# The Gelu branch's input product in four pairs of output tiles, seven block products a pair, block sums on GpSimd

## The chip, the cores and the metric

The kernel runs on one core of one Trainium2 chip, in one launch. The metric is the device time of that launch in microseconds. Everything is 32-bit floating point.

## The reference

Two blocks follow each other on a sequence of 512 tokens with 1024 features. The first block has two layers; each is a mixer and an FFN behind a norm that a conditioning vector scales and shifts. The mixer of the first layer is the recurrent one, and the change lies in its first line:

```python
def recurrent_mixer(h, w_y, b_y, w_in, b_in, conv_w, conv_b, w_a, b_a, w_x, b_x, lam, w_out, b_out):
    gate_branch = jax.nn.gelu(jnp.einsum("bsd,dw->bsw", h, w_y) + b_y)
    xr = jnp.einsum("bsd,dw->bsw", h, w_in) + b_in
    xr = causal_depthwise_conv(xr, conv_w, conv_b)
    xr = rg_lru(xr, w_a, b_a, w_x, b_x, lam)
    return jnp.einsum("bsw,wd->bsd", xr * gate_branch, w_out) + b_out
```

h is 512 x 1024, and w_y, w_in and w_out are 1024 x 1024. After this mixer comes the FFN of the first layer (1024 to 4096 and back), the second layer (a pooling mixer, an FFN), and the second block: two layers of attention and a mixture of 16 experts.

## The kernel before

The kernel is one program written out by hand for each engine: TensorE (pe), VectorE (dve), ScalarE (act), GpSimd (pool) and the DMA queue of SyncE (sp) each run their own list in order, and wait on counting semaphores of each other. Nothing is reordered but by the hand that wrote the list. Features lie on the 128 partitions, in eight tiles of 128 (c, or k for the inner dimension); the 512 tokens lie along the free axis. hT is the normed input, xT the residual.

The recurrent mixer of layer 0 stands on TensorE as follows. x_in(c) makes the eight tiles of h w_in. For each of four halves h = 0 to 3, gates(2h) and gates(2h+1) make the two gate products of two tiles; x_in of later tiles lies between. y(c) makes a tile of h w_y: eight chunks of the inner dimension with 512 columns (tokens), into PSUM bank c % 2. One matmul call leaves two instructions in the trace. y(0) stands in front of the last two gates, y(1) to y(7) behind them, and then comes the output product wo, whose first four tiles run over k in step with z_done, the finished products of scan and gate.

For a y tile ScalarE does gelu_in (Identity with bias from PSUM to gelu_b, then Square) and gelu_tanh; VectorE does gelu_arg (two operations of 128x512) and gelu_out (two more, the second one makes the tile of z in gate_v). Between them VectorE does scan(c) for each tile, after ScalarE's square root of that tile. All square roots stand together on ScalarE, behind the last gates. Eight adds on xT for the bias of the output product stand behind tile 3.

GpSimd before does nothing but issue DMAs in this stage. Its loop over 80 pieces of w_mod (128 x 1024, three buffers mod_in) issues piece i when VectorE has used piece i - 3. VectorE's mod_piece(i) multiplies a piece by the conditioning vector and adds it up: pieces 0 to 13 beside the convolution, 14 to 23 beside the output product, and from 24 on one for each tile of the FFN's first product (ffn_first, TensorE line 2205; VectorE lines 1260 and 1261, then mod_piece(24 + i)). In the FFN, TensorE starts tile i when VectorE has given u_free for tile i - 2. Ahead of piece index 16 GpSimd issues second_tables(): 40 small DMAs of gains, router weights and other vectors of the second block, and 16 of the bias tables.

The weights of the first block go through four slots of 2 MB (RING1, RING1_SLOT) on SyncE's queue; the two halves of w_y lie in slots 3 and 0, and are loaded from 59.68 us on.

Of the kernel before, what the change touches and what calls it, by code (L numbers as in the profile page):

```python
# [18 lines left out]
P = 128  # L19
# [72 lines left out]
def program(nc, a, out):  # L92
    with ExitStack() as ctx:
# [210 lines left out]
        U_BASE, MIX_BASE, WS_BASE, WS2_BASE, T_BASE1, T2_BASE = (0, 48), (0, 96), (0, 44), (32, 76), (0, 13), (4, 17)  # L304
# [8 lines left out]
        WO_BANK = (2, 3, 4, 5, 0, 1)  # L313
        MOD_AT = {(0, 11): 5, (0, 19): 6, (0, 22): 7, (0, 26): 8, (0, 30): 9}
# [13 lines left out]
        QSB_BASE, TC_BASE, WSC_BASE = 14, 25, 92  # L328
# [57 lines left out]
        def _(sp):  # L386
# [6 lines left out]
            def consumed(key):  # L393
# [8 lines left out]
                if kind == "y":  # L402
                    return "y_ps", 4 * key[1] + 4
# [133 lines left out]
        def _(act):  # L537
# [84 lines left out]
            def gelu_in(c):  # L622

                act.wait_ge(sm["y_ps"], c + 1)
                A(gelu_b[:, c, :], ps[:, c % 2, :], ACT.Identity, bias=vA[:, c + 32:c + 33]).then_inc(sm["y_sb"], 1)
                act.wait_ge(sm["y_sb"], c + 1)
# [12 lines left out]
            for h in range(4):  # L639
                if h < 3:  # L640
                    x_in(2 * h + 2)
                    x_in(2 * h + 3)
                else:
                    gelu_in(0)
# [314 lines left out]
        def _(dve):  # L959
# [167 lines left out]

            def gelu_arg(c):

                t, g = tmp[c % 2], gelu_b[:, c, :]  # L1130
                dve.wait_ge(sm["y_act"], max(2 * c, 1))
# [3 lines left out]
            def gelu_out(c):  # L1135

                g = gelu_b[:, c, :]
                dve.wait_ge(sm["y_act"], min(2 * c + 3, 2 * KC))
# [9 lines left out]
            for h in range(4):  # L1148
# [5 lines left out]
                elif h == 3:  # L1154
                    gelu_arg(0)
                for c in (2 * h, 2 * h + 1):
                    gated(c)
# [211 lines left out]
            def first_block(p):  # L1369

                dve.wait_ge(sm["q_sb"], 2 * p + 1)
# [8 lines left out]
            def lower_right(p):  # L1380

                dve.wait_ge(sm["q_sb"], 2 * p + 2)
# [30 lines left out]
            dve.wait_ge(sm["q_sb"], 2)  # L1413
# [1696 lines left out]
```

## Time and profile before

| | us |
|---|---|
| median of three runs (lowest to highest) | 2545.95 (2545.57 to 2547.84) |
| span of the profiled execution | 2546.6 |
| TensorE busy | 2466.4 (97%) |
| VectorE busy | 1204.1 (47%) |
| ScalarE busy | 473.8 (19%) |
| GpSimd busy, DMA issues included | 141.4 (6%) |

The page gives busy times over the whole span. The stage of the change is a stretch of some 70 us in it, from 100 to 170 us, and it is read by windows and by the order of time on each engine, in us from the start of the span. A row in order of time has its start, the time to the end of the group, engine, line, operation, what it writes and reads, and in brackets the idle time before it and who ended that. Lines are those of the kernel before.

### The profile page before, as it was taken

What the parts mean: (1) busy time and instruction counts of PE and PEld (TensorE: products, weight loads), DVE (VectorE), ACT (ScalarE), POOL (GpSimd) and SP (SyncE); (2) the same over time, 40 slices, a digit from 0 to 9 for tenths busy, and PEclk for the clock granted to TensorE, in tenths of its full rate; (3) what the DMA queues carried; (4) which work ended last, traced back from release to release, by engine and by line L of the source; (5) the groups of instructions that cost most, each with busy time, mean ns of one, the idle gap of its engine ahead of it and who ended that gap; (6) DMA issues with size and microseconds to landing.
All of it is one profiled execution on the core that took longest, in us unless ns stands there. A gap on an engine that the chain in (4) does not pass through costs nothing.

```text
span 2546.6 us, 27195 instructions
## 1 busy us (share of the span) xinstructions
PE 2466.4 (97%) x11011; PEld 1540.6 (60%) x11011; DVE 1204.1 (47%) x2112; ACT 473.8 (19%) x1010; POOL 141.4 (6%) x237
## 2 busy tenths in 40 slices
PE   8999999999999999999999999889999999998899
PEld 4458888888888888776653333333776553333333
DVE  4677898745765644636641212112736641221112
ACT  3432121002222001224610000000224510000000
POOL 1321110000000000001100000000001000000000
PEclk9999999999999999999999999999999999999999
DMA  8635774551334225112259999999321249999998
GB/s 312 215 105 182 265 248 148 157 149 57 130 111 133 67 66 168 65 42 124 72 198 401 427 428 426 428 428 416 115 88 79 110 185 418 427 427 428 427 427 352
DMA packets 187100, 601.81 MB, mean 236 GB/s; under 512 B 8960, under 2 KB 123328, under 8 KB 161632
## 3 DMA queue, kind: packets, MB, share of 16 engines
q1 hardware_dynamic: 169072, 544.59, 55.3%
q0 software_dynamic: 16608, 51.22, 5.9%
q10 hardware_dynamic: 1296, 4.25, 0.4%
q8 instruction: 89, 1.46, 0.2%
q14 instruction: 35, 0.29, 0.0%
HBM read 593.74 MB, written 6.29 MB: 236 GB/s over the span
## 4 chain that ended last, share of the span: by engine, by line
PE 80%; DMA 14%; DVE 4%; SPq 1%; issue 1%; ACT 1%; DVEq 0%; ACTq 0%
DMA arena<-in_w_down 14%; PE ps L2236 11%; PE ps L2842 10%; PE ps L2361 7%; PE ps L2876 7%; PE ps L2247 6%; PE ps L2746 4%; PE ps L2539 4%; PE ps L2205 4%; PE ps L2479 3%; PE ps L2152 2%; PE ps L2272 2%; PE ps L2130 2%; PE ps L2499 2%; PE ps L2887 2%; PE ps L2681 1%
## 5 line engine op out<-in xcount | busy, mean ns | idle before, releaser
L2236 PE MATMUL ps<-arena 128*128 128x256 f32 x1280 | 278.0, 380 | 0.0
L2236 PEld LDWEIGHTS ps<-arena 128*128 128x128 f32 x1280 | 243.1, 190 | 33.2 <-issue 1.1
L2842 PE MATMUL ps<-arena,first 128*64 128x512 f32 x1024 | 231.4, 594 | 12.3 <-DMA arena<-in_w_up 12.3
L2876 PE MATMUL ps<-arena 128*64 128x512 f32 x896 | 210.8, 629 | 23.1 <-DMA arena<-in_w_down 21.7
L2842 PE MATMUL ps<-arena 128*64 128x512 f32 x1024 | 232.1, 595 | 0.5 <-DMA arena<-in_w_up 0.5
L2361 PE MATMUL ps<-arena 128*128 128x256 f32 x896 | 193.8, 379 | 0.1
L2361 PEld LDWEIGHTS ps<-arena 128*128 128x128 f32 x896 | 170.5, 190 | 23.3 <-issue 0.5
L2842 PEld LDWEIGHTS ps<-arena,first 128*64 128x64 f32 x1024 | 73.3, 137 | 161.5 <-issue 136.8
L2876 PEld LDWEIGHTS ps<-arena 128*64 128x64 f32 x896 | 68.0, 145 | 163.1 <-issue 161.3
L2842 PEld LDWEIGHTS ps<-arena 128*64 128x64 f32 x1024 | 73.1, 137 | 138.7 <-issue 130.3
L2247 PE MATMUL ps<-arena 128*128 128x256 f32 x672 | 146.0, 380 | 0.0
L2247 PEld LDWEIGHTS ps<-arena 128*128 128x128 f32 x672 | 127.8, 190 | 17.0
L1987 DVE TENSOR_SCALAR arena<-ps,arena 128x512 f32<-128x512 f32 x32 | 22.7, 747 | 243.6 <-PE ps L2876 218.7
L1963 DVE SCALAR_TENSOR_TENSOR arena<-arena,ps 128x512 f32<-128x512 f32 x32 | 22.0, 687 | 222.4 <-ACT arena L952 222.4
L2746 PE MATMUL ps<-arena 128*128 128x512 f32 x256 | 115.3, 598 | 0.0
L1965 DVE SCALAR_TENSOR_TENSOR arena<-arena,ps 128x512 f32<-128x512 f32 x32 | 22.0, 687 | 196.8 <-PE ps L2842 196.8
L952 ACT ACTIVATE arena<-ps 128x512 f32<-128x512 f32 x32 | 19.1, 597 | 502.1 <-PE ps L2842 502.1
L2205 PE MATMUL ps<-arena 128*128 128x256 f32 x512 | 112.4, 380 | 0.0
L2205 PEld LDWEIGHTS ps<-arena 128*128 128x128 f32 x512 | 97.3, 190 | 13.3 <-issue 0.5
L2887 PE MATMUL ps<-arena 128*128 128x512 f32 x224 | 104.7, 600 | 0.0
L2539 PE MATMUL ps<-arena 128*128 128x256 f32 x448 | 97.4, 379 | 0.0
L1949 DVE TENSOR_TENSOR arena<-ps,arena 128x512 f32<-128x512 f32 x112 | 77.4, 691 | 40.6 <-PE ps L2887 40.5
(489 smaller groups left out, 3283.5 us busy)
## 6 DMA issues: line engine op xcount, KB each, us to landing
arena<-in_w_gate SPq DMA_DIRECT2D x64, 2048.0 KB, 37.7
arena<-in_w_up SPq DMA_DIRECT2D x64, 2048.0 KB, 36.5
arena<-in_w_down SPq DMA_DIRECT2D x54, 2048.0 KB, 35.7
arena<-in_ffn_w SPq DMA_DIRECT2D x24, 2048.0 KB, 9.8
arena<-in_w_mod POOLq DMA_DIRECT2D x80, 512.0 KB, 5.1
arena<-in_ffn_w SPq DMA_DIRECT2D x32, 1024.0 KB, 7.5
arena<-in_w_down SPq DMA_DIRECT2D x16, 1024.0 KB, 37.0
arena<-in_w_in SPq DMA_DIRECT2D x10, 1536.0 KB, 11.6
```

The source lines that it names most:

```text
L1949: V.tensor_tensor(x, ps[:, MO_BANK[n % 4], :], x, add).then_inc(sm["mo_added"], 1)
L2130: ins = mm(ps[:, c % 2, :], w[:, k, P * (c % 4):P * (c % 4) + P], hT[:, k, :], start=(k == 0), stop=(k == KC - 1))
L2205: ins = mm(ps[:, 2 * (i % 2) + k // 4, 0:256], w[:, k, P * (i % 4):P * (i % 4) + P], hT[:, k, 0:256], start=(k % 4 == 0), stop=(k % 4 == 3))
L2236: ins = mm(ps[:, i % 6, 0:256], src[:, k, P * j:P * j + P], x[:, k, :], start=(k == 0), stop=(k == 3))
L2247: ins = mm(ps[:, F2A_BANK[n], 0:256], w[:, f, :], x[:, f, :], start=(f == 0), stop=(f == 15))
L2361: ins = mm(ps[:, bank, 0:256], w[:, f, :], x[:, f, :], start=(f == 0), stop=(f == 15))
L2479: ins = mm(out_ps, hnT[:, k, cols:cols + out_ps.shape[0]], w[:, k, :], start=(k == 0), stop=(k == KC - 1))
L2539: ins = mm(ps[:, bank, 0:256], w[:, k, :], x[:, k, :], start=(k == 0), stop=(k == 3))
L2746: ins = mm(ps[:, OUT_BANK[n], :], mixT(k)[:, P * t:P * t + P], w[:, (k + 2) % 8 % 4, 512 * half:512 * half + 512], start=(k == ks[0]), sto ...
L2842: ins = mm(ps[CAP * half:CAP * half + CAP, bank, :], xsT[q][:, k, CAP * (e % 2):CAP * (e % 2) + CAP], wv[:, k, 512 * half:512 * half + 512 ...
L2876: ins.append(mm(ps[CAP * par:CAP * par + CAP, YE_BANK[half], :], hT2[par][:, k, CAP * q:CAP * q + CAP], w[par][0][:, k, 512 * half:512 * h ...
L2887: mm(ps[:, MO_BANK[n % 4], :], oh[:, P * t:P * t + P], ye[half], start=True, stop=True).then_inc(sm["mo_ps"], 1)
```

## The change

w_y is worked in four pairs p of output tiles. For a pair, the inner dimension is cut in two halves of 512, the two output tiles and the two halves of the tokens make the other cuts, and the 2 x 2 blocks are multiplied by seven products in place of eight, each of four chunks with 256 columns (tokens), into seven PSUM banks' halves (Y_BANK). That takes sums of blocks. GpSimd makes four sums of h once (128x1024 each, the first one in place in hT) and four sums of w_y for each pair (128x512 each, three of them in place in the ring slot), in y_sums(). VectorE puts the products together in y_out(p), seven operations of 128x256 that also add the bias; ScalarE first copies two of the seven products out of PSUM (y_parts). The order on VectorE and ScalarE becomes one by pairs: gelu_arg and gelu_out of two tiles stand together, the scans of tiles 0 to 3 and the eight adds on xT come ahead of y_out(1). y_pair(0) stands where y(0) stood, in front of the last gates.

On GpSimd, y_sums() stands in the loop ahead of piece index 17, and second_tables() goes from index 16 to index 24. Semaphores of later parts get other base values. The slots of w_y are given back after two pairs each.

```diff
-        U_BASE, MIX_BASE, WS_BASE, WS2_BASE, T_BASE1, T2_BASE = (0, 48), (0, 96), (0, 44), (32, 76), (0, 13), (4, 17)
+        U_BASE, MIX_BASE, WS_BASE, WS2_BASE, T_BASE1, T2_BASE = (0, 48), (0, 96), (16, 60), (48, 92), (4, 17), (8, 21)
...
+        Y_BANK = ((0, 1, 6, 4, 5, 0, 1),) + ((6, 2, 3, 4, 5, 0, 1),) * 3
+        def y_bank(p, i):
+            return ps[:, Y_BANK[p][i], 0:256]
+        def y_blocks(p):
+            s, value = ring1_landed(("y", p // 2))
+            w = ring1[s].rearrange("p (k n) -> p k n", k=KC)
+            lo = 256 * (p % 2)
+            return (w[:, i:i + 4, lo + j:lo + j + P] for j in (0, P) for i in (0, 4))
+        y_t2, y_t3 = (at(51424 + 1024 * i, 1024, "p (k n) -> p k n", k=4) for i in range(2))
+        y_t4 = at(50400, 1024, "p (k n) -> p k n", k=4)
+        y_s1 = at(53472, 512, "p (k n) -> p k n", k=4)
...
-            def gelu_in(c):
-                act.wait_ge(sm["y_ps"], c + 1)
-                A(gelu_b[:, c, :], ps[:, c % 2, :], ACT.Identity, bias=vA[:, c + 32:c + 33]).then_inc(sm["y_sb"], 1)
-                act.wait_ge(sm["y_sb"], c + 1)
+            def y_parts(p):
+                for n, (i, part) in enumerate(((0, gelu_b[:, 2 * p, 256:512]), (2, gelu_b[:, 2 * p + 1, 256:512]))):
+                    act.wait_ge(sm["y_ps"], 7 * p + i + 1)
+                    A(part, y_bank(p, i), ACT.Copy).then_inc(sm["q_sb"], 1)
+            def gelu_square(c):
+                act.wait_ge(sm["y_sb"], 4 * (c // 2) + (4, 3)[c % 2])
...
-                    gelu_in(0)
+                    y_parts(0)
+                    gelu_square(0)
+                    gelu_square(1)
...
-            for c in range(1, KC):
-                gelu_in(c)
-                gelu_tanh(c - 1)
-            gelu_tanh(KC - 1)
+            for p in range(4):
+                if p:
+                    y_parts(p)
+                    gelu_square(2 * p)
+                    gelu_square(2 * p + 1)
+                gelu_tanh(2 * p)
+                gelu_tanh(2 * p + 1)
...
+            def y_out(p):
+                def product(i):
+                    dve.wait_ge(sm["y_ps"], 7 * p + i + 1)
+                    return y_bank(p, i)
+                g0, g1 = (gelu_b[:, 2 * p + j, :] for j in range(2))
+                b0, b1 = (vA[:, 32 + 2 * p + j:33 + 2 * p + j] for j in range(2))
+                dve.wait_ge(sm["q_sb"], 2 * p + 1)
+                V.scalar_tensor_tensor(g0[:, 0:256], product(1), b0, g0[:, 256:512], add, add).then_inc(sm["y_sb"], 1)
+                chain(V.tensor_tensor(g0[:, 256:512], g0[:, 256:512], product(4), add))
+                chain(V.tensor_tensor(g1[:, 0:256], g0[:, 256:512], product(3), add))
+                dve.wait_ge(sm["q_sb"], 2 * p + 2)
+                chain(V.tensor_tensor(g0[:, 256:512], g0[:, 256:512], g1[:, 256:512], add))
+                V.scalar_tensor_tensor(g1[:, 256:512], g1[:, 0:256], b1, g1[:, 256:512], add, add).then_inc(sm["y_sb"], 1)
+                V.scalar_tensor_tensor(g1[:, 0:256], g1[:, 0:256], b1, product(5), add, sub).then_inc(sm["y_sb"], 1)
+                V.scalar_tensor_tensor(g0[:, 256:512], product(6), b0, g0[:, 256:512], add, add).then_inc(sm["y_sb"], 1)
...
             scan(0)
-            for c in range(1, KC):
-                scan(c)
-                gelu_out(c - 1)
-                gelu_arg(c)
-                if c == 3:
-                    dve.wait_ge(sm["mod_cols"], vector_value(2))
-                    chain(V.tensor_tensor(small[:, 1, :], modc[:, 16:24], vA[:, 112:120], mul))
-                    for k in range(KC):
-                        chain(V.tensor_scalar(xT[:, k, :], xT[:, k, :], small[:, 1, k:k + 1], None, add))
-            gelu_out(KC - 1)
+            gelu_out(0)
+            scan(1)
+            gelu_out(1)
+            scan(2)
+            scan(3)
+            dve.wait_ge(sm["mod_cols"], vector_value(2))
+            chain(V.tensor_tensor(small[:, 1, :], modc[:, 16:24], vA[:, 112:120], mul))
+            for k in range(KC):
+                chain(V.tensor_scalar(xT[:, k, :], xT[:, k, :], small[:, 1, k:k + 1], None, add))
+            for p in range(1, 4):
+                y_out(p)
+                if p < 3:
+                    scan(2 * p + 2)
+                gelu_arg(2 * p)
+                gelu_arg(2 * p + 1)
+                if p < 3:
+                    scan(2 * p + 3)
+                gelu_out(2 * p)
+                gelu_out(2 * p + 1)
...
-            def y(c):
-                if c % 4 == 0:
-                    landed(("y", c // 4))
-                if c >= 2:
-                    pe.wait_ge(sm["y_sb"], c - 1)
-                else:
-                    pe.wait_ge(sm["xi_sb"], 7 + c)
-                w = ring1[ring1_landed(("y", c // 4))[0]].rearrange("p (k n) -> p k n", k=KC)
-                for k in range(KC):
-                    ins = mm(ps[:, c % 2, :], w[:, k, P * (c % 4):P * (c % 4) + P], hT[:, k, :], start=(k == 0), stop=(k == KC - 1))
-                ins.then_inc(sm["y_ps"], 1)
+            def y_pair(p):
+                a11, a12, a21, a22 = y_blocks(p)
+                landed(("y", p // 2))
+                for i, (w, x, s_n, t_n) in enumerate(((a11, h_b11, 0, 0), (a12, h_b21, 0, 0), (y_s1, h_t1, 1, 1), (a21, y_t3, 2, 3),
+                                                      (a11, y_t2, 3, 2), (a22, y_t4, 0, 4), (a12, h_b22, 4, 0))):
+                    if p > 1:
+                        read, value = (("q_sb", -1), ("y_sb", -3), ("q_sb", 0), ("y_sb", -2), ("y_sb", -2), ("y_sb", -1), ("y_sb", 0))[i]
+                        pe.wait_ge(sm[read], (2 if read == "q_sb" else 4) * p + value)
+                    else:
+                        read, value = ((("xi_sb", 7), ("xi_sb", 8), ("xi_sb", 8), ("gate_act", 10), ("gate_act", 10), ("q_sb", 1), ("y_sb", 1)),
+                                       (("q_sb", 2), ("gate_act", 16), ("gate_act", 16), ("gate_act", 14), ("gate_act", 14), ("y_sb", 3), ("y_sb", 4)))[p][i]
+                        pe.wait_ge(sm[read], value)
+                    if s_n:
+                        pe.wait_ge(sm["ws_ready"], 4 * p + s_n)
+                    if t_n:
+                        pe.wait_ge(sm["t_ready"], t_n)
+                    for k in range(4):
+                        ins = mm(y_bank(p, i), w[:, k, :], x[:, k, :], start=(k == 0), stop=(k == 3))
+                    ins.then_inc(sm["y_ps"], 1)
             for h in range(4):
                 if 1 <= h < 3:
                     x_in(2 * h + 2)
                     x_in(2 * h + 3)
                 elif h == 3:
-                    y(0)
+                    y_pair(0)
+                    pe.wait_ge(sm["y_sb"], 2)
                 gates(2 * h)
                 gates(2 * h + 1)
                 if h == 1:
                     mod_sum(2)
-            for c in range(1, KC):
-                y(c)
+            for p in range(1, 4):
+                y_pair(p)
...
-            pe.wait_ge(sm["gate_act"], 16)
+            pe.wait_ge(sm["q_sb"], 8)
+            pe.wait_ge(sm["y_sb"], 13)
             for k in range(KC):
                 pe.wait_ge(sm["z_done"], k + 1)
                 for n in range(4):
+                    if k == 0 and n == 2:
+                        pe.wait_ge(sm["y_sb"], 14)
                     wo(n, [k])
             landed(("out", 1))
-            pe.wait_ge(sm["y_sb"], 8)
+            pe.wait_ge(sm["y_sb"], 16)
...
+            def y_sums():
+                for p in range(4):
+                    a11, a12, a21, a22 = y_blocks(p)
+                    s, value = ring1_landed(("y", p // 2))
+                    pool.wait_ge(r1_in[s], value)
+                    if p:
+                        pool.wait_ge(sm["y_ps"], 7 * p - 4)
+                    G.tensor_tensor(y_s1, a21, a22, add).then_inc(sm["ws_ready"], 1)
+                    G.tensor_tensor(a21, a11, a21, ALU.subtract).then_inc(sm["ws_ready"], 1)
+                    if p == 0:
+                        pool.wait_ge(sm["xi_ps"], 8)
+                        pool.wait_ge(sm["mod_sum"], 1)
+                        G.tensor_tensor(h_t1, h_t1, h_b11, ALU.subtract).then_inc(sm["t_ready"], 1)
+                        pool.wait_ge(sm["t_ready"], 1)
+                        G.tensor_tensor(y_t2, h_b22, h_t1, ALU.subtract).then_inc(sm["t_ready"], 1)
+                        pool.wait_ge(sm["t_ready"], 2)
+                        G.tensor_tensor(y_t3, y_t2, h_b11, ALU.subtract).then_inc(sm["t_ready"], 1)
+                        G.tensor_tensor(y_t4, y_t2, h_b21, ALU.subtract).then_inc(sm["t_ready"], 1)
+                    pool.wait_ge(sm["ws_ready"], 4 * p + 1)
+                    pool.wait_ge(sm["y_ps"], 7 * p + 1)
+                    G.tensor_tensor(a11, y_s1, a11, ALU.subtract).then_inc(sm["ws_ready"], 1)
+                    pool.wait_ge(sm["ws_ready"], 4 * p + 3)
+                    pool.wait_ge(sm["y_ps"], 7 * p + 2)
+                    G.tensor_tensor(a12, a12, a11, ALU.subtract).then_inc(sm["ws_ready"], 1)
             pool.wait_ge(sm["mrow_ps"], 4)
             for i in range(8 * 10):
                 n, k = divmod(i, KC)
                 l, j = divmod(n + 2, 6)
-                if n == 2 and k == 0:
+                if n == 3 and k == 0:
                     second_tables()
+                if i == 17:
+                    y_sums()
```

## Rows read from the trace of the kernel before

**Rows 1.** Windows: busy us of PE, PEld, DVE, ACT, POOL (x instructions), granted clock, DMA share, GB/s.

```profile
131.00:146.00 15.00, 15.00 (x37) 6.64 (x36) 10.31 (x16) 7.29 (x11) 10.19 (x19) 1.00 0.32 65
```

**Rows 2.** Order of time on TensorE, 100 to 270 us: start, length, line, tiles, count.

```profile
100.91 7.03 PE L2117 MATMUL ps<-arena 128*128 128x512 f32 x16
...
107.77 7.03 PE L2130 MATMUL ps<-arena 128*128 128x512 f32 x16
...
121.50 48.23 PE L2130 MATMUL ps<-arena 128*128 128x512 f32 x112
...
169.57 27.79 PE L2152 MATMUL ps<-arena 128*128 128x256 f32 x128
...
230.07 20.23 PE L2205 MATMUL ps<-arena 128*128 128x256 f32 x93
```

**Rows 3.** Order of time on VectorE, 127 to 151 us; idle time before in brackets.

```profile
127.21 0.69 DVE L1125 TENSOR_TENSOR arena<-arena 128x512 f32<-128x512 f32 x1 [1.36 <-ACT arena L651]
...
129.19 0.69 DVE L1125 TENSOR_TENSOR arena<-arena 128x512 f32<-128x512 f32 x1
...
134.67 0.69 DVE L1139 SCALAR_TENSOR_TENSOR arena<-arena 128x512 f32<-128x512 f32 x1 [3.53 <-ACT arena L634]
...
136.01 0.42 DVE L1132 TENSOR_SCALAR arena<-arena 128x512 f32<-128x512 f32 x1
...
137.07 0.69 DVE L1125 TENSOR_TENSOR arena<-arena 128x512 f32<-128x512 f32 x1
...
146.87 4.14 DVE L1171 TENSOR_SCALAR arena<-arena,first 128x512 f32<-128x512 f32 x8
```

**Rows 4.** Order of time on ScalarE, 126 to 135 us.

```profile
126.39 5.01 ACT L651 ACTIVATE arena<-arena,tiny 128x512 f32<-128x512 f32 x8
...
132.65 1.28 ACT L634 ACT_TABLE_LOAD   x1
...
133.94 0.63 ACT L634 ACTIVATE arena<-arena 128x512 f32<-128x512 f32 x1
```

**Rows 5.** Groups by line and form: busy us, mean ns, idle before and releaser.

```profile
L1179 DVE SCALAR_TENSOR_TENSOR arena<-ps,first,arena 128x256 f32<-128x256 f32 x16 | 7.7, 480 | 17.2 <-PE ps L2152 17.0
...
L1035 DVE TENSOR_TENSOR arena<-arena 128x256 f32<-128x256 f32 x14 | 5.9, 420 | 0.2
...
L3013 POOL TENSOR_TENSOR arena<-arena 128x512 f32<-128x512 f32 x8 | 10.2, 1271 | 52.4 <-ACT arena L887 52.4
...
L2997 POOL TENSOR_SCALAR arena<-arena,const 128x512 f32<-128x512 f32 x6 | 9.4, 1567 | 982.6 <-PE ps L2656 982.6
```

**Rows 6.** Order of time on GpSimd: issues of w_mod pieces 16, 17 and 24.

```profile
94.08 0.53 POOL L2992 DMA_DIRECT2D arena<-in_w_mod  x1 [3.49 <-DVE arena L1023]
...
146.25 0.59 POOL L2992 DMA_DIRECT2D arena<-in_w_mod  x1
...
198.56 0.53 POOL L2992 DMA_DIRECT2D arena<-in_w_mod  x1 [2.00 <-DVE arena L1023]
```

**Rows 7.** Groups of GpSimd's DMA issues with their pauses, 60 to 235 us.

```profile
L2976 POOL DMA_DIRECT2D wr<-in_w_router x4 | 3.0, 760 | 13.2 <-issue 13.2
...
L2953 POOL DMA_DIRECT2D tbl<-in_rpb x16 | 8.9, 562 | 4.8 <-issue 4.8
...
L2962 POOL DMA_DIRECT2D first<-in_norm_ffn x2 | 1.0, 514 | 3.3 <-issue 3.3
```

**Rows 8.** Order of time on VectorE, 230 to 234 us.

```profile
230.19 0.75 DVE L1020 TENSOR_SCALAR arena<-arena,first 128x1024 f32<-128x1024 f32 x1
...
231.30 1.75 DVE L1046 RECIPROCAL arena<-arena 128x256 f32<-128x256 f32 x1
```

**Rows 9.** DMA issues by tile, 50 to 300 us: count, size, median us to landing.

```profile
arena<-in_w_mod POOLq DMA_DIRECT2D x42, 512.0 KB, 4.8
```

**Rows 10.** Order of time on TensorE, 1588 to 1602 us: a wait for w_down.

```profile
1587.77 6.18 PE L2876 MATMUL ps<-arena 128*64 128x512 f32 x28
...
1597.91 4.49 PE L2876 MATMUL ps<-arena 128*64 128x512 f32 x12 [3.96 <-DMA arena<-in_w_down]
```

More of the change, by code:

```diff
@@ L327, in program @@
         PAIR_BANK = (4, 5, 6, 7, 0, 1, 2, 3, 4, 5, 6, 7, 3, 4, 5, 6, 7, 3, 4, 5, 6, 7, 3, 4, 0, 1, 2, 7)
-        QSB_BASE, TC_BASE, WSC_BASE = 14, 25, 92
+        QSB_BASE, TC_BASE, WSC_BASE = 22, 29, 108
         pair_t = [at(20480 + 1024 * i, 1024, "p (k n) -> p k n", k=4) for i in range(4)]
@@ L402, in consumed @@
                 if kind == "y":
-                    return "y_ps", 4 * key[1] + 4
+                    return "y_ps", 14 * key[1] + 14
                 if kind == "out":
@@ L1126, in scan @@
                 chain(V.tensor_tensor_scan(xr[:, c, 0:512], xc[:, c, :], gate_v[:, c, :], 0.0, mul, add))
+            def y_out(p):
[13 more added lines that the diff above has]
+                V.scalar_tensor_tensor(g0[:, 256:512], product(6), b0, g0[:, 256:512], add, add).then_inc(sm["y_sb"], 1)
             def gelu_arg(c):
                 t, g = tmp[c % 2], gelu_b[:, c, :]
-                dve.wait_ge(sm["y_act"], max(2 * c, 1))
+                dve.wait_ge(sm["y_act"], 4 * (c // 2) + 1 + c % 2)
                 chain(V.tensor_scalar(t, t, 0.044715, 1.0, mul, add))
@@ L1137, in gelu_out @@
                 g = gelu_b[:, c, :]
-                dve.wait_ge(sm["y_act"], min(2 * c + 3, 2 * KC))
+                dve.wait_ge(sm["y_act"], 4 * (c // 2) + 3 + c % 2)
                 V.scalar_tensor_tensor(g, tmp[c % 2], 1.0, g, add, mul).then_inc(sm["g_done"], 1)
@@ L1154, in _ @@
                 elif h == 3:
+                    y_out(0)
                     gelu_arg(0)
+                    gelu_arg(1)
                 for c in (2 * h, 2 * h + 1):
@@ L1369, in first_block @@
             def first_block(p):
-                dve.wait_ge(sm["q_sb"], 2 * p + 1)
+                dve.wait_ge(sm["q_sb"], 8 + 2 * p + 1)
                 chain(to_x(p, 0, qa[0]))
@@ L1380, in lower_right @@
             def lower_right(p):
-                dve.wait_ge(sm["q_sb"], 2 * p + 2)
+                dve.wait_ge(sm["q_sb"], 8 + 2 * p + 2)
                 chain(V.tensor_tensor(ua[1], ua[1], qa[1], add))
@@ L1412, in _ @@
             mod_piece(74)
-            dve.wait_ge(sm["q_sb"], 2)
+            dve.wait_ge(sm["q_sb"], 10)
             mod_piece(75)
@@ L1432, in _ @@
             mod_piece(78)
-            dve.wait_ge(sm["q_sb"], 4)
+            dve.wait_ge(sm["q_sb"], 12)
             chain(V.tensor_tensor(ua[0], ua[0], qa[1], add))
@@ L1449, in _ @@
             hidden_sum(7)
-            dve.wait_ge(sm["q_sb"], 6)
+            dve.wait_ge(sm["q_sb"], 14)
             chain(V.tensor_tensor(ua[1], ua[0], made(2, 7), add))
@@ L1551, in _ @@
                 x11, x12, x21, x22 = xT[:, p, 0:256], xT[:, p, 256:], xT[:, p + 4, 0:256], xT[:, p + 4, 256:]
-                dve.wait_ge(sm["q_sb"], 6 + 2 * p + 1)
+                dve.wait_ge(sm["q_sb"], 14 + 2 * p + 1)
                 chain(V.scalar_tensor_tensor(x11, q_s[0], gate[0], x11, mul, add))
@@ L1556, in _ @@
                 dve.wait_ge(sm["f2_ps"], done + 6)
-                dve.wait_ge(sm["q_sb"], 6 + 2 * p + 2)
+                dve.wait_ge(sm["q_sb"], 14 + 2 * p + 2)
                 chain(V.tensor_tensor(u_s[0], q_s[0], ps[:, 4, 0:256], add))
@@ L2290, in _ @@
             layer_product(0, 3, ws0[4], u_b22)
-            pe.wait_ge(sm["q_sb"], 1)
+            pe.wait_ge(sm["q_sb"], 9)
             sums_in(0, 3)
@@ L2296, in _ @@
             wx = landed(("f2", 0, 1))
-            pe.wait_ge(sm["q_sb"], 2)
+            pe.wait_ge(sm["q_sb"], 10)
             layer_product(1, 1, wx[:, 0:2048], u_b11)
@@ L2314, in _ @@
             mod_sum(11)
-            pe.wait_ge(sm["q_sb"], 3)
+            pe.wait_ge(sm["q_sb"], 11)
             sums_in(1, 4)
@@ L2325, in _ @@
             layer_product(2, 2, wx[:, 2048:], u_b21)
-            pe.wait_ge(sm["q_sb"], 4)
+            pe.wait_ge(sm["q_sb"], 12)
             sums_in(2, 2)
@@ L2336, in _ @@
             layer_product(2, 7, ws0[3], u_t24)
-            pe.wait_ge(sm["q_sb"], 5)
+            pe.wait_ge(sm["q_sb"], 13)
             layer_tile(20, 0, 3)
@@ L2341, in _ @@
             x_is(2)
-            pe.wait_ge(sm["q_sb"], 6)
+            pe.wait_ge(sm["q_sb"], 14)
             sums_in(2, 4)
```

## The prediction

> **What bounds the kernel now.** Of the views I read the windows first: in the stretch of the change TensorE is busy all the time, 15.00 of 15 us, VectorE 10.31, and the granted clock is full (1.00, its 2.4 GHz level) [rows 1]. Then TensorE's order of time [rows 2]: each row begins where the work before it ends, from the gates at 100.91 through the first y tile (107.77), the gates of the last half (their end is the start of the next row, 121.50), seven y tiles to 169.57, the output product and the FFN (from 230.07 its second tile). Nobody makes TensorE wait there, so a microsecond taken from it is a microsecond off the end, and a wait put into it is one on. VectorE's and ScalarE's rows [rows 3, 4] show what a wait would be for: the scan and gelu steps, one behind the other. Last I read GpSimd's queue [rows 6, 7], because the change puts work into it and moves a block of DMAs along it.
>
> **Term 1, the products themselves.** Before, a y tile takes 6.87 us ([rows 2]: the gates of a half take 100.91 to 107.77, 6.86; from there to 121.50 stand a y tile and the gates of the next half, 13.73), so eight are 6.87 + 48.07 = 54.9 us. A product of the change is four chunks of 256 columns, eight instructions. The output product has that shape: 128 instructions in 27.79 us [rows 2], 0.217 us each, so 1.74 us a product, 12.16 a pair, 48.6 for four. On TensorE alone the change is worth 6.3 us.
>
> **Term 2, what the pairs wait for.** The first pair stands in front of the last gates, where one tile stood: 12.16 against 6.87. So the last gates end at 126.80 instead of 121.50, 5.3 us later. I call that end G and hang the rest on it by the distances of before.
> - GpSimd is in time for the first pair. Its 128x512 two-input operation takes 1.27 us [rows 5]; of its size there are 16, and four of twice that size, which I take at 2.5 us (not below 1.3; above, twice the 1.57 of its slower one-input form [rows 5], 3.1). It is free from about 95.7 (the sixteenth issue at 94.08 [rows 6] and one more). The first two weight sums end near 98.3; the four of h may start when the last x_in product ends, 100.9, and end at 103.5, 106.0, 108.6 and 111.2; the products that need the first, third and fourth start at 111.2, 113.0 and 116.5. Covered by 4 us; at 3.1 each still covered. That cover is what hides these sums; without it each is 2.5 us on TensorE.
> - VectorE is not in time for the others. The scan starts 5.71 us after G (127.21 - 121.50 [rows 2, 3]), at 132.5, and takes 1.98 (127.21 to 129.19). The new order puts gelu_out(0) behind it, which needs a tanh that ScalarE does after eight square roots and a table load. These end 9.90 us after G (126.39 + 5.01), the load is 1.28 and the tanh 0.63 [rows 4]: 138.6. From there VectorE does gelu_out(0) 1.34, a scan, gelu_out(1), two scans (1.34 is 134.67 to 136.01, a gelu_arg 1.06 is 136.01 to 137.07 [rows 3]) and the eight bias adds on xT (4.14 and 0.2): 138.7 + 2 x 1.34 + 3 x 1.98 + 4.34 = 151.65. Only then comes y_out(1).
> - TensorE does the second pair from 126.80 to 138.96. The third pair's first product waits for a bank that ScalarE copies after its two tanh (139.2 + 0.5), and ends at 141.4. Its second product writes bank 2, which the first operation of y_out(1) frees. That is at 152.1 (a 128x256 operation is 0.42 to 0.48 [rows 5], say 0.45 with the chain's wait). TensorE stands for 10.7 us. This is a new wait, behind which the whole output product is queued.
> - From there VectorE sets the pace: y_out is seven operations, 3.0 us; scan, two gelu_arg, scan, two gelu_out are 1.98 + 2.12 + 1.98 + 2.68 = 8.76. So y_out(2) starts at 163.4 and y_out(3) at 175.2. TensorE ends the fourth pair at 174.7 (six products 10.4 from 152.1, one more, then six from 164.3), and its output product wants bank 2 (175.7) and, after 0.87 us, bank 4, freed by the fifth operation of y_out(3): 177.4. Before, that point was 169.57 + 0.87.
> So the output product goes on 7.0 us later than before: 6.3 us of saved product have become 7.0 of loss, as VectorE has 28 more operations and a later order. ScalarE's eight Identity become eight smaller copies, off the path. The last z tiles (about 182.5 and 184) are needed near 187 and wait for nobody.
>
> **Term 3, the tables.** second_tables() is 56 small DMAs issued by GpSimd. Before, it ran ahead of the 17th piece of w_mod: GpSimd's rows go from 94.08 to 146.25 [rows 6], 51.65 us with the issue of 0.53 left out. Nobody waited, since that piece is used after 184. Of the 51.65, 21.3 are pauses of the queue (13.2 + 4.8 + 3.3 [rows 7]), some beside the bulk loads of that time. The change puts it ahead of the 25th piece. GpSimd's issue of the 24th was at 198.56 [rows 6]; 7.0 later is 205.6. VectorE needs the 25th at 230.19 + 7.0 = 237.2 (its first use, [rows 8]). The length: between 30.3 (no pause) and 51.65 (all of them). I take 49, near the upper end, because the count of small DMAs is the same and only one of the two bulk loads falls into the new stretch. So the 25th piece is issued at 205.6 + 0.5 + 49 = 255.1 and landed 4.8 us later [rows 9]: 259.9. VectorE stands at it for 22.7 us, in front of the mean square of the second half and of the second FFN tile. It then needs 2.86 us (230.19 to 233.05 [rows 8]) and two operations (0.87), so that tile's u_free is given at 263.7. The fourth FFN tile waits for that on TensorE. Without it, it would start at 230.07 + 32 x 0.217 + 7.0 = 244.0. The wait is 19.7 us. In the FFN TensorE runs without a gap [rows 2], so nothing gives it back. The pieces behind come at their usual rate, as GpSimd issues each when one is used.
>
> **Term 4, the clock.** After a wait of 3.96 us the w_down product in [rows 10] does 12 instructions in 4.49 us, 0.37 each, where 28 before it did 0.22 each: it runs at the lower level for a while, 12 x 0.15 = 1.8 us. Two long waits appear. What the first costs is hidden, as VectorE sets the pace there; the second costs TensorE 1.8 (0 to 4, with VectorE's backlog of normed and pieces in the two tiles after).
>
> **Sum.** 7.0 + 19.7 + 1.8 = 28.5 us. The profiled execution's span is 2546.6, the median of the runs 2545.95, 0.65 less; I put the sum on the median: 2574.5.
>
> **Contention.** In [rows 5] GpSimd's 128x512 takes the same 1.27 in all eight, beside a VectorE that mostly has one input in SBUF; no row shows VectorE with two SBUF inputs beside it. From below I take nothing; from above, that VectorE stands through each GpSimd operation on the stretch that counts: six (of pairs three and four, after 138.7) x 1.27 = 7.6 us, and two more where the sums of h meet the convolution. The nearest rows say nothing, so it is not in the sum. The Trainium skill, SBUF — State Buffer, section "Who interferes with whom", says that a VectorE instruction with two SBUF inputs and a GpSimd instruction that reads SBUF exclude each other for the whole of one; no run here shows it yet. By that rule this change would pay the upper end.
>
> **The rivals.**
> - Faster: both waits are hidden, the 6.3 us stay, 2539.6. It decides at TensorE's third pair: y_out(1) would have to start before 141 instead of 151.6, and the tables would have to be through before 232. For it speaks only that VectorE is idle for some 4 us behind the first scan; against it, its 13 us of scans, gelu and adds in front of y_out(1), and the length of the tables. 0.03.
> - The tables are short: without pauses (30.3 us) the 25th piece lands at 241.2 and TensorE waits 1.0 us; total 7.0 + 1.0, 2554. For: pauses beside bulk loads. Against: some of the pauses fall where no bulk load ran. 0.07.
> - The pairs are better hidden than I think (y_out(1) some 7 us earlier), the tables are not: -6.3 to 0 + 21.5, about 2564. 0.05.
> - Locked ports, 7.6 to 9.6 us on top: about 2583. 0.21.
> - All of it small, within 0.2% of before: 0.02.
>
> **How the numbers follow.** The forecast, 2574.5, has 0.62; its own bounds are a table block of 44 to 54 us and a clock term of 0 to 4, so 2568 to 2582. With the locked ports the range goes up to 2587, and downwards I take in half of the hidden pairs: 2562. About 0.2 is left out. A measurement of this kernel can tell 0.2%, 5.1 us. Slower by more than that: 0.62 + 0.21 + 0.07 + 0.05 = 0.95; within: 0.02; faster: 0.03.
>
> **What the profile of the changed kernel would show.** Term 1: four groups of 56 instructions, 12.2 us each where nothing waits. Term 2: TensorE idle about 10 us near 141 to 152, ended by VectorE's first operation of y_out(1), and the output product starting near 176. Term 3: GpSimd's small DMAs from about 206 to 255, then VectorE waiting some 22 us for a DMA of w_mod, and TensorE some 20 us for VectorE in the FFN's fourth tile. Term 4: a clock below 1.00 behind these waits. I am wrong if the second gap is missing (the tables went faster, or the piece is not waited for), or if VectorE's two-input operations are longer beside GpSimd's (the rival).

## The result and the profile after

The changed kernel takes 2586.93 us (median of four runs, 2584.51 to 2589.41) against 2546.89 before (2545.57 to 2548.53): 1.0152 times by the runs, 95% interval 1.0140 to 1.0164; the medians lie 40.0 us apart. The forecast was 2574.5, its range 2562 to 2587. The sign held. That the range held too is partly luck: the median falls 0.07 us inside it, two of the four runs lie above 2587, and its upper end came from the rival of the locked ports (2583), to which the time lies nearer than to the forecast. Some 12 us are to be accounted for.

Order of time on TensorE, changed kernel (span 2582.1 us), where [rows 2] stood before. L2194 is a product of a pair, L2172 gates, L2217 the output product, L2273 and L2304 the FFN.

```profile
107.55 8.80 PE L2194 MATMUL ps<-arena 128*128 128x256 f32 x40
120.73 5.41 PE L2194 MATMUL ps<-arena 128*128 128x256 f32 x16 [4.39 <-ACT arena L642]
125.98 7.03 PE L2172 MATMUL ps<-arena 128*128 128x512 f32 x16
132.85 12.25 PE L2194 MATMUL ps<-arena 128*128 128x256 f32 x56
...
159.18 14.05 PE L2194 MATMUL ps<-arena 128*128 128x256 f32 x56 [11.60 <-DVE arena L1163]
...
186.55 29.54 PE L2217 MATMUL ps<-arena 128*128 128x256 f32 x128 [2.13 <-DVE arena L1163]
...
248.80 7.07 PE L2273 MATMUL ps<-arena 128*128 128x256 f32 x32
275.19 33.10 PE L2273 MATMUL ps<-arena 128*128 128x256 f32 x144 [19.32 <-DVE arena L1316]
...
322.16 8.15 PE L2304 MATMUL ps<-arena 128*128 128x256 f32 x37
```

The same view of the kernel before, the one row that answers to the last:

```profile
282.14 8.15 PE L2236 MATMUL ps<-arena 128*128 128x256 f32 x37
```

Read from the start, this execution is 0.22 us ahead at 107.55 (107.77 in [rows 2]). The last gates end at 132.85, where 126.80 was forecast. The second FFN tile starts at 248.80 and not at 230.07: 18.95 us lost with the 0.22. The FFN's second product starts at 322.16 and not at 282.14: 40.24, so that the FFN's wait and what follows it make up 21.29 of it. The distance is still 40 at 1057.62 us of the kernel before (1097.77 in the changed one) and ends at 35.7 in these two executions; those are 36.7 us apart as runs (2584.51 and 2547.84), the medians 40.0. So the loss is made in this stretch, and what comes later moves it by some us: the kernel of the additions below (reads_alone), which shows no loss in this stretch, is 1.9 us ahead of the kernel before at 1686.09 and 1.3 behind at 2164.97. The loss is made mainly by three waits that [rows 2] does not have, 4.39, 11.60 and 19.32, and the low clock behind them. The first one is in no line of the forecast's sum.

Order of time on VectorE, changed kernel; L1127 and L1129 are the convolution, L1163 the start of a y_out, L1176 and L1177 gelu_arg, L1150 the first half of a scan.

```profile
100.93 2.62 DVE L1127 TENSOR_SCALAR arena<-arena,first 128x512 f32<-128x512 f32 x1
103.59 8.24 DVE L1129 SCALAR_TENSOR_TENSOR arena<-arena,first 128x512 f32<-128x512 f32 x3
111.76 1.49 DVE L1127 TENSOR_SCALAR arena<-arena,first 128x512 f32<-128x512 f32 x1
113.28 4.98 DVE L1129 SCALAR_TENSOR_TENSOR arena<-arena,first 128x512 f32<-128x512 f32 x3
...
148.10 1.57 DVE L1183 SCALAR_TENSOR_TENSOR arena<-arena 128x512 f32<-128x512 f32 x1
...
158.65 0.48 DVE L1163 SCALAR_TENSOR_TENSOR arena<-ps,first,arena 128x256 f32<-128x256 f32 x1
...
163.57 1.31 DVE L1176 TENSOR_SCALAR arena<-arena 128x512 f32<-128x512 f32 x1
164.91 1.64 DVE L1177 TENSOR_TENSOR arena<-arena 128x512 f32<-128x512 f32 x1
...
176.19 1.55 DVE L1150 TENSOR_TENSOR arena<-arena 128x512 f32<-128x512 f32 x1
...
185.81 0.47 DVE L1163 SCALAR_TENSOR_TENSOR arena<-ps,first,arena 128x256 f32<-128x256 f32 x1
...
270.46 0.75 DVE L1045 TENSOR_SCALAR arena<-arena,first 128x1024 f32<-128x1024 f32 x1 [21.47 <-DMA arena<-in_w_mod]
```

The same view of the kernel before, its convolution of the last two tiles:

```profile
98.87 0.55 DVE L1102 TENSOR_SCALAR arena<-arena,first 128x512 f32<-128x512 f32 x1
99.45 2.33 DVE L1104 SCALAR_TENSOR_TENSOR arena<-arena,first 128x512 f32<-128x512 f32 x3
...
102.50 2.33 DVE L1104 SCALAR_TENSOR_TENSOR arena<-arena,first 128x512 f32<-128x512 f32 x3
```

Order of time on GpSimd, changed kernel: sums of h (L3064 to L3069), the third weight sum (L3072), the first of the tables, and the 25th piece of w_mod.

```profile
100.93 2.35 POOL L3064 TENSOR_TENSOR arena<-arena 128x1024 f32<-128x1024 f32 x1 [2.94 <-PE ps L2159]
103.35 2.41 POOL L3066 TENSOR_TENSOR arena<-arena 128x1024 f32<-128x1024 f32 x1
...
108.48 2.81 POOL L3069 TENSOR_TENSOR arena<-arena 128x1024 f32<-128x1024 f32 x1
111.24 1.72 POOL L3072 TENSOR_TENSOR arena<-arena 128x512 f32<-128x512 f32 x1
...
217.72 0.52 POOL L3030 DMA_DIRECT2D first<-in_norm_mix  x1
...
266.39 0.59 POOL L3088 DMA_DIRECT2D arena<-in_w_mod  x1
```

Order of time on ScalarE, changed kernel; L642 is the two copies of y_parts(0):

```profile
118.90 1.52 ACT L635 ACTIVATE arena<-arena,first 128x512 f32<-128x512 f32 x2 [9.18 <-DVE arena L1139]
120.33 0.63 ACT L642 ACTIVATE arena<-ps 128x256 f32<-128x256 f32 x2
```

The views are read together. The sums of h run from 100.93 to 111.3 and four weight sums behind them until 117.71, and beside them the convolution takes 17.3 us (100.93 to 118.26) for two tiles that took 5.96 before (98.87 to 104.83). Each of the first tile's three operations with two inputs takes 2.75 (8.24 / 3), about the length of one sum of h, and 0.78 before; each of the second tile's takes 1.66 (4.98 / 3), beside the shorter weight sums. The convolution also starts 2.3 us late, since an operation of VectorE ahead of it met the first two weight sums (L1139, 3.48 us from 95.06; 0.68 before). What VectorE does next is therefore late, so ScalarE's L635 waits 9.18 for it, and the copies stand behind L635 in ScalarE's list. The sixth product of the first pair needs the bank that the first copy frees. That is TensorE's 4.39.

### The profile page after: what moved, and what is told of

Same layout as the page of the kernel before. It is cut to its first block, busy times and chain, and to the rows that moved or that the text cites. A ratio compares the mean times of both kernels' runs of the same rounds, so it can differ in the third digit from the quotient of the medians.

```text
span 2582.1 us, 27481 instructions
## 1 busy us (share of the span) xinstructions
PE 2466.4 (96%) x11107; PEld 1560.9 (60%) x11107; DVE 1237.2 (48%) x2140; ACT 470.7 (18%) x1010; POOL 174.5 (7%) x257
## 3 DMA queue, kind: packets, MB, share of 16 engines
HBM read 593.74 MB, written 6.29 MB: 232 GB/s over the span
## 4 chain that ended last, share of the span: by engine, by line
PE 72%; DMA 16%; DVE 7%; issue 2%; ACT 1%; POOL 1%; SPq 1%; DVEq 0%; ACTq 0%
DMA arena<-in_w_down 14%; PE ps L2304 11%; PE ps L2910 9%; PE ps L2429 7%; PE ps L2944 7%; PE ps L2315 5%; PE ps L2814 4%; PE ps L2607 4%; PE ps L2273 3%; PE ps L2547 3%; PE ps L2340 2%; DMA arena<-in_w_mod 2%; PE ps L2567 2%; PE ps L2955 2%; PE ps L2749 1%
## 5 line engine op out<-in xcount | busy, mean ns | idle before, releaser
L2304 PE MATMUL ps<-arena 128*128 128x256 f32 x1280 | 278.1, 380 | 0.1
L2304 PEld LDWEIGHTS ps<-arena 128*128 128x128 f32 x1280 | 242.6, 190 | 33.9 <-issue 1.2
L2273 PE MATMUL ps<-arena 128*128 128x256 f32 x512 | 114.4, 384 | 19.3 <-DVE arena L1316 19.3
L2273 PEld LDWEIGHTS ps<-arena 128*128 128x128 f32 x512 | 98.2, 192 | 33.7 <-issue 20.1
```

Source lines behind the costliest of these rows:

```text
L2273: ins = mm(ps[:, 2 * (i % 2) + k // 4, 0:256], w[:, k, P * (i % 4):P * (i % 4) + P], hT[:, k, 0:256], start=(k % 4 == 0), stop=(k % 4 == 3))
L2304: ins = mm(ps[:, i % 6, 0:256], src[:, k, P * j:P * j + P], x[:, k, :], start=(k == 0), stop=(k == 3))
```

## What the experiments told apart

**Theories.** A: the tables cost 20 to 22 us of it, by GpSimd's queue. B: the rest is 7 us of VectorE's order and amount of work (the forecast's term 2) and some 12 us of GpSimd and VectorE shutting each other out. Rivals: the tables only cover a wait that would appear elsewhere; the 12 us come from the pairs' order on VectorE, not from GpSimd.

**The tables, taken out and put in alone.** The first kernel is the changed one with second_tables() behind the whole loop:

```diff
-                if n == 3 and k == 0:
-                    second_tables()
...
+            second_tables()
```

> The changed kernel with second_tables() behind the loop over the w_mod pieces instead of ahead of the 25th. Theory (the tables cost a wait of their own, 19.3 us on TensorE in the fourth FFN tile and 1.8 of low clock behind it): 21 us less than the changed kernel, about 2566 us, and VectorE's wait of 21.5 us for the 25th piece gone. Rival (the piece would come late anyway, as GpSimd is behind with its sums): less than 5 us gained, 2582 or more.

Measured: 2564.91 us, 1.0068 times the kernel before (1.0051 to 1.0085), 22.0 us less than the changed kernel. TensorE, the FFN in one piece:

```profile
249.89 38.19 PE L2273 MATMUL ps<-arena 128*128 128x256 f32 x176
```

The second kernel is that of before with the tables where the change puts them, and nothing else:

```diff
-                if n == 2 and k == 0:
+                if n == 3 and k == 0:
```

> The kernel before with only second_tables() moved from piece index 16 to 24. Theory: the same wait without any pairs, 17 to 23 us of TensorE idle in the fourth FFN tile, 2565 to 2572 us. Rival (only together with the late pairs does it meet the piece): under 5 us, 2552 or less.

Measured: 2568.96 us, 1.0078 (1.0061 to 1.0094), 21.0 us more than before. TensorE and VectorE:

```profile
254.41 34.23 PE L2205 MATMUL ps<-arena 128*128 128x256 f32 x144 [16.75 <-DVE arena L1261]
```

```profile
249.68 0.75 DVE L1020 TENSOR_SCALAR arena<-arena,first 128x1024 f32<-128x1024 f32 x1 [18.89 <-DMA arena<-in_w_mod]
```

TensorE's wait of 16.75 is a little under the 17 to 23 that were expected, and the low clock behind it costs more than in the changed kernel: 34.23 us for 144 instructions, 31.25 at the rate of 38.19 for 176. The wait comes and goes with the place of the block, by itself and within the change, and the times move by the same 21 to 22 us. It is no part of the products.

**GpSimd's operations without the change.** The kernel before, tables behind the loop, and on GpSimd 19 adds and a memset on memory that nobody uses, at the places of the change's sums; then the same with memsets only, which read nothing:

```diff
+                def one(n):
+                    G.tensor_tensor(at(52448, n), at(52448, n), at(51424, n), add).then_inc(sm["col_set"], 1)
...
+                one(512)
+                one(512)
+                pool.wait_ge(sm["xi_ps"], 8)
+                for _ in range(4):
+                    one(1024)
+                for _ in range(4):
+                    one(512)
+                for c in (2, 4, 6):
+                    pool.wait_ge(sm["y_ps"], c)
+                    for _ in range(3):
+                        one(512)
```

```diff
-                    G.tensor_tensor(at(52448, n), at(52448, n), at(51424, n), add).then_inc(sm["col_set"], 1)
+                    G.memset(at(51424, 5 * n // 2), 0.0).then_inc(sm["col_set"], 1)
```

> The kernel before with second_tables() behind the loop and, in its place, 19 additions and one memset of GpSimd on spare memory, of the sizes and about at the times of the block sums; nothing waits for them. Theory (a VectorE instruction with two SBUF inputs and a GpSimd instruction that reads SBUF shut each other out): the convolution of tiles 6 and 7 takes 13 to 18 us instead of 5.9 and the gates of the last half come late, 3 to 8 us on top, 2550 to 2555 us. Rival (the convolution was slow in the changed kernel for another reason): convolution 6 us, 2547 us.

> The same as reads_alone with memsets of about that length in place of the additions, so GpSimd is as busy but reads nothing. Theory (it is the reading that shuts out): convolution 6 us, 2547 us. Rival (any work of GpSimd in SBUF slows VectorE): convolution over 12 us and the time of reads_alone.

Measured: 2548.80 us, 1.0004 (0.9994 to 1.0013), with the adds; 2548.35, 1.0003 (0.9993 to 1.0013), with the memsets. Neither costs time. VectorE's convolution with the adds, and then TensorE's last gates:

```profile
99.81 5.18 DVE L1104 SCALAR_TENSOR_TENSOR arena<-arena,first 128x512 f32<-128x512 f32 x3
...
107.52 7.14 DVE L1104 SCALAR_TENSOR_TENSOR arena<-arena,first 128x512 f32<-128x512 f32 x3
```

```profile
115.04 7.03 PE L2117 MATMUL ps<-arena 128*128 128x512 f32 x16
```

VectorE with the memsets:

```profile
98.72 0.87 DVE L1102 TENSOR_SCALAR arena<-arena,first 128x512 f32<-128x512 f32 x1
99.62 2.33 DVE L1104 SCALAR_TENSOR_TENSOR arena<-arena,first 128x512 f32<-128x512 f32 x3
102.23 1.88 DVE L1102 TENSOR_SCALAR arena<-arena,first 128x512 f32<-128x512 f32 x1 [0.28 <-ACT arena L599]
```

The stretching is shown and the expected time (2550 to 2555 with the adds) is missed. Adds stretch three two-input operations from 2.33 to 5.18 and 7.14; memsets leave them at 2.33. That it is the reading of an add which does it, and nothing else in which it differs from a memset, these two runs alone do not show. But with the order of before the convolution ends at 114.66, and the gates that need it start at 115.04, when TensorE is through with y(0): it is 0.4 us in time. The same lock costs nothing there and 6 us in the change, because there ScalarE's copies of the pair stand behind VectorE. The Trainium skill, SBUF — State Buffer, section "Who interferes with whom", says that a VectorE instruction with two SBUF inputs contends with a GpSimd instruction that reads SBUF and not with one that only writes; both halves agree with these rows.

**The sums of h on VectorE.** The changed kernel with late tables, the four sums of h moved from GpSimd to VectorE, behind the convolution:

```diff
+            def h_sums():
+                V.tensor_tensor(h_t1, h_t1, h_b11, sub).then_inc(sm["t_ready"], 1)
+                dve.wait_ge(sm["t_ready"], 1)
+                V.tensor_tensor(y_t2, h_b22, h_t1, sub).then_inc(sm["t_ready"], 1)
+                dve.wait_ge(sm["t_ready"], 2)
+                V.tensor_tensor(y_t3, y_t2, h_b11, sub).then_inc(sm["t_ready"], 1)
+                V.tensor_tensor(y_t4, y_t2, h_b21, sub).then_inc(sm["t_ready"], 1)
...
+                    if h == 2:
+                        h_sums()
```

> tables_late with the four sums of h made by VectorE behind the convolution instead of GpSimd. Theory (GpSimd's four long reads shut VectorE out of the convolution, so gated, decay and ScalarE's copy of the first product come late, and the sixth product of the first pair waits 4.4 us and then runs at the lower clock): the wait is gone, 6 us less than tables_late, about 2559 us. Rival (the copy is late behind VectorE's and ScalarE's own work, and 5 us more on VectorE make it later): no gain or up to 5 us slower, 2565 to 2570.

Measured: 2561.82 us, 1.0056 (1.0039 to 1.0072), 3.1 less than with late tables alone, half of what was expected. The two intervals overlap, so the rows have to carry the reading. VectorE and TensorE:

```profile
102.80 2.33 DVE L1129 SCALAR_TENSOR_TENSOR arena<-arena,first 128x512 f32<-128x512 f32 x3
...
110.38 2.18 DVE L1193 TENSOR_TENSOR arena<-arena 128x1024 f32<-128x1024 f32 x1
...
114.69 3.43 DVE L1139 SCALAR_TENSOR_TENSOR arena<-arena 128x512 f32<-128x512 f32 x2
```

```profile
119.29 3.72 PE L2205 MATMUL ps<-arena 128*128 128x256 f32 x16 [2.35 <-ACT arena L642]
...
183.45 1.10 PE L2228 MATMUL ps<-arena 128*128 128x256 f32 x4 [2.14 <-DVE arena L1163]
```

The convolution is back at 2.33 for three, and the wait of 4.39 goes to 2.35, not to nothing: the weight sums of GpSimd now meet the sums of h (2.18 us, 1.22 in the next kernel) and L1139 (3.43 for two, 1.29 there). The rest is taken away in the next kernel.

**No sums on GpSimd.** As the last, and GpSimd's 16 weight sums work on one column each; this leaves most of the block sums out of the computation.

```diff
-                    G.tensor_tensor(y_s1, a21, a22, add).then_inc(sm["ws_ready"], 1)
+                    G.tensor_tensor(y_s1[:, 0, 0:1], a21[:, 0, 0:1], a22[:, 0, 0:1], add).then_inc(sm["ws_ready"], 1)
```

> h_on_vector with GpSimd's sixteen sums of weight blocks made on one column instead of 512; the products take the blocks as they then are, so this part of the computation is left out. Theory (each sum shuts VectorE out of its two-input instructions for up to its length): VectorE's scan, gelu_arg and gelu_out keep their 0.42, 0.69 and 1.22 us, and 3 to 5 us less than h_on_vector. Rival (no price on the path): within 1 us.

Measured: 2557.04 us, 1.0031 (1.0020 to 1.0042), 4.8 less than the last. TensorE and VectorE:

```profile
107.84 12.25 PE L2205 MATMUL ps<-arena 128*128 128x256 f32 x56
...
152.26 24.52 PE L2205 MATMUL ps<-arena 128*128 128x256 f32 x104 [10.74 <-DVE arena L1163]
176.62 27.83 PE L2228 MATMUL ps<-arena 128*128 128x256 f32 x128
...
237.16 38.20 PE L2284 MATMUL ps<-arena 128*128 128x256 f32 x176
```

```profile
151.72 0.48 DVE L1163 SCALAR_TENSOR_TENSOR arena<-ps,first,arena 128x256 f32<-128x256 f32 x1
...
175.13 0.48 DVE L1163 SCALAR_TENSOR_TENSOR arena<-ps,first,arena 128x256 f32<-128x256 f32 x1
```

With the sums of h on VectorE, where they delay nothing, this is term 2 of the forecast with nothing else in it: y_out(1) at 151.72 (forecast 151.65), y_out(3) at 175.13 (175.2), a wait of 10.74 (10.7), the output product at 176.62, and the second FFN tile 7.0 us later than before (237.16 against 230.07, this execution 0.07 behind at 107.84). That the size fits so well is partly luck: TensorE's third and fourth pair take 24.52 us for 104 instructions (22.75 at the rate of 12.25 for 56), low clock that the forecast held to be hidden, and they end just when VectorE gives the banks. At that tile the kernel with the sums of h on VectorE is at 244.75 and the one with late tables at 249.89. With the starts set off (their first products begin at 108.14 and 107.76) the weight sums cost 7.3, and the sums of h on GpSimd 5.5 more than on VectorE: 12.8 in all, of which 0.9 is a first pair that with late tables ran longer at the low clock than in the changed kernel (6.29 us for its last 16 instructions, not 5.41). The medians say 7.9. With late tables the median is 17.0 above before, 2.9 less than its shift of 19.8 at the FFN; that of this kernel is 9.1 above, 2.1 more than its 7.0. Both differences arise in the second block: in the traces the kernel with late tables is 18.4 behind the kernel before at 1173.71 us and 16.9 at 2462.40, this one 6.9 at 1173.71 and 9.8 at 2521.67. Why is open. So 12 to 13 us is the price at the FFN, and of the whole time it is 7.9 by the medians.

**Who sets the pace of pairs three and four.** Two kernels on the base of the sums of h on VectorE. In one the eight adds on xT (4.3 us) go behind the last gelu_out, in the other y_out(1) goes ahead of scan(2), so that the long wait of TensorE is taken away without taking work from VectorE:

```diff
-            dve.wait_ge(sm["mod_cols"], vector_value(2))
...
-                    chain(V.tensor_scalar(xT[:, k, :], xT[:, k, :], small[:, 1, k:k + 1], None, add))
             for p in range(1, 4):
...
                 gelu_out(2 * p + 1)
+            dve.wait_ge(sm["mod_cols"], vector_value(2))
...
+                chain(V.tensor_scalar(xT[:, k, :], xT[:, k, :], small[:, 1, k:k + 1], None, add))
```

```diff
             gelu_out(1)
+            y_out(1)
             scan(2)
...
-                y_out(p)
+                if p > 1:
+                    y_out(p)
```

> h_on_vector with the eight bias adds on xT moved behind the last gelu_out, where VectorE is idle. Theory (from the last gates to the output product VectorE sets the pace, by its work): 4.3 us less than h_on_vector. Rival (TensorE's or ScalarE's order sets it): within 1 us of h_on_vector.

> h_on_vector with y_out(1) moved ahead of scan(2), scan(3) and the adds. Theory (VectorE's sum of work sets the pace): TensorE's wait for y_out(1) falls from 11.6 to about 3 us, but the time stays within 1 us of h_on_vector, the waits turn up later. Rival (the wait at the third pair is itself the price): 6 to 8 us less than h_on_vector.

Measured: adds last 2559.00 us, 1.0043 (1.0026 to 1.0060); y_out(1) early 2562.98, 1.0061 (1.0044 to 1.0077). TensorE of the first and of the second:

```profile
150.52 25.77 PE L2206 MATMUL ps<-arena 128*128 128x256 f32 x104 [7.24 <-DVE arena L1163]
178.48 1.10 PE L2229 MATMUL ps<-arena 128*128 128x256 f32 x4 [2.19 <-DVE arena L1163]
```

```profile
148.87 12.31 PE L2207 MATMUL ps<-arena 128*128 128x256 f32 x48 [3.26 <-DVE arena L1163]
167.68 3.75 PE L2207 MATMUL ps<-arena 128*128 128x256 f32 x8 [6.50 <-ACT arena L642]
...
184.83 1.10 PE L2230 MATMUL ps<-arena 128*128 128x256 f32 x4 [1.45 <-DVE arena L1163]
```

By the times y_out(1) early cannot be told from its base, 2561.82. Adds last is 2.8 less where 4.3 were expected; its slowest run (2560.94) lies just under the base's fastest (2561.23), and the intervals overlap. The traces are clearer. Without the adds in the way the output product starts at 178.48 in place of 183.45, though the wait is still there; with y_out(1) early the wait falls from 11.62 to 3.26, another of 6.50 opens, and the output product starts at 184.83. A part of these distances arose ahead of the edit, in the first pair: the last gates start at 121.65 with the adds last, at 124.00 with y_out(1) early and at 122.85 in the base. From there to the output product it is 56.8, 60.8 and 60.6 us, so that the adds are worth 3.8 and the place of y_out(1) nothing. Where TensorE waits does not matter; the sum of VectorE's work ahead of the last y_out does.

These runs point to no version that beats the kernel before. Without the tables' wait and without GpSimd's sums the median is 9.1 us above it, and moving the adds took 5.0 off the start of the output product at most; if the two add up, which was not run, 9.1 - 5.0 is still a loss.

## Why the prediction was right, and where it was not

| step | forecast | changed kernel |
|---|---|---|
| a pair on TensorE, nothing waiting | 12.16 | 12.25 (132.85) |
| end of the last gates | 126.80 | 133.07 |
| from there to y_out(1) | 24.85 | 25.80 |
| y_out(1) to y_out(3) | 23.55 | 27.16 |
| y_out(3) to the output product, low clock counted in | 1.33 | 2.49 |
| output product later than before | 7.0 | 18.95 |
| block of the tables | 49 | 48.67 (217.72 to 266.39) |
| TensorE's wait for the 25th piece | 19.7 | 19.32 |
| clock behind that wait | 1.8 | 1.85 |

(133.07 is 132.85 and the 0.22 by which the execution is ahead.)

**Terms 1, 3 and 4** held. The tables went as the pauses of [rows 7] and the issues of [rows 6] had it, 11.6 us later than I put them (217.72, not 206.1), because the stage ahead of them was late; VectorE's first use moved with them, so the wait kept its size. They cost the same 21 us in the kernel of before. The clock is 33.10 us for 144 instructions that take 31.25 at the rate of the tables_late row (38.19 for 176). What the clock cost behind the third pair's wait (14.05 us for 56 instructions, 12.25 in the pair before) was hidden, as forecast: TensorE still waits 2.13 for VectorE at the output product.

**Term 2** was mis-sized: 18.95 for 7.0. Its working, VectorE's list after the last gates, was right to a tenth where nothing else ran, as the kernel without sums on GpSimd shows. What failed are two sentences beside it. "GpSimd is in time for the first pair ... covered by 4 us": its sums were in time (the last sum of h ended at 111.3, 111.2 forecast), but I asked only whether GpSimd would be late, not what its reads do to the convolution that runs at the same time. And "ScalarE's eight Identity become eight smaller copies, off the path": the copies free banks, they stand in ScalarE's list behind work that waits for VectorE, and so a late convolution reaches TensorE through them. Cost: a wait of 4.39, and 1.78 of low clock behind it (16 instructions in 5.25 us, 120.73 to 125.98, where 3.47 is their usual time), 6.2 of the 6.27 in the second line of the table.

**Contention** was left out of the sum because "the nearest rows say nothing"; its upper end, 7.6 to 9.6, stood with the rival. That choice, a term put at nothing, was the error of the forecast. On the stretch after the first pair it cost less than that end: the operation at 148.10 took 1.57 and not 0.69, and four later ones, three of them shown, add (1.31 - 0.42) + (1.64 - 0.69) + (1.49 - 0.42) + (1.55 - 0.68) = 3.8 (0.42, 0.69 and 0.68 from the same lines where GpSimd is idle). In the first pair it cost 6.2 in place of the "two more" operations. At the output product 1.2 more are lost: 1.75 of low clock (29.54 us where 27.79 are usual), less 0.6 because it starts 0.74 behind y_out(3) and not 1.33. That is 0.9 + 3.8 + 6.2 + 1.2 = 12.1, the 12 that were missing. By the medians of the experiments the sums on GpSimd cost 7.9, inside the rival's 7.6 to 9.6; the two ways of counting differ by what happens in the second block, and which one the whole time follows is open. The Trainium skill's rule, which I cited for the upper end, was the better guide than the silence of rows that could not show it.

**Rivals.** Locked ports came true, beside all of the forecast's terms and not in their place; its time was 4 us short. Tables short: the block had one long pause of 8 us and smaller ones, 48.67 in all, not 30.3. Faster and pairs hidden: y_out(1) came at 158.65, 17.7 us after the 141 from which the first of these decides, and 7 us after the forecast.

The low clock is in the rows of the windows of the changed kernel (columns as in [rows 1]), behind the first wait, at the output product and behind the last wait, 0.72, 0.82 and 0.64 in the third column from the right. 1.00 is the level of 2.4 GHz, and these are means of windows that hold some time at the lower level, 1.2 GHz:

```profile
120.00:126.00 6.00, 5.26 (x17) 4.31 (x18) 3.75 (x8) 0.95 (x3) 0.00 (x0) 0.72 0.00 0
...
186.50:196.00 9.50, 9.45 (x36) 8.08 (x37) 6.96 (x14) 2.41 (x4) 0.00 (x0) 0.82 0.55 202
...
275.20:280.00 4.80, 4.80 (x14) 3.96 (x15) 4.76 (x10) 2.14 (x5) 0.67 (x2) 0.64 0.37 119
```

## What to carry to other kernels

Work that is moved to an idle GpSimd is not free if VectorE works on two inputs from SBUF at that time: price it by the operations of VectorE that it meets, and follow the delay through every list that waits for VectorE, down to the copy that frees a bank. Fewer products help only as far as the engine that puts them together keeps up; here VectorE got more work and a later order, and its sum, not the place of TensorE's wait, set the end. A block of small DMAs that is moved along a queue takes its whole length with it: look for who is next on that queue and when that one is needed.

## What the runs showed that I had not expected

- The times fit two engines that take turns by whole instructions, in both directions. Beside GpSimd sums of 2.41 to 2.81 us a two-input operation of VectorE takes 2.75 and not 0.78, and a weight sum of GpSimd takes 1.72 and not the 1.27 of [rows 5].
- VectorE's operations that take one input from PSUM and one from SBUF are not held up: the y_out rows with a PSUM input keep 0.41 to 0.48 in the changed kernel at 173.25 to 176.3, beside the weight sums that start at 173.37 and 175.93 and take 1.27 each.
- An operation with one tensor input is held up too. The convolution's first one takes 2.62 and 1.49 beside the sums (0.55 and 0.64 before), and 0.87 and 1.88 beside memsets, which leave two-input operations alone. The Trainium skill, SBUF — State Buffer, section "Who interferes with whom", counts tensor_scalar among the operations that can take the port pair that VectorE shares with GpSimd; the memset rows agree with that.
